# Causal masks from matmuls into the scan, one product for each row of 1/rms, and another place for the last pair of scores

**Profiler page.** The page is one execution under the profiler, slowest core; times in us unless marked ns, Lnnn a source line. Parts: engine busy times, 40 slices in busy tenths (PEclk is TensorE's granted clock), DMA queues, the critical chain, the costliest instruction groups (busy, mean ns, idle before and its releaser), DMA issues.

```text
span 267.0 us, 4215 instructions; the slowest of 8 cores (266.2 to 267.0 us)
## 1 busy us (share of the span) xinstructions
PE 260.1 (97%) x1655; PEld 227.4 (85%) x1655; DVE 185.5 (69%) x319; ACT 140.7 (53%) x217; POOL 34.2 (13%) x62
## 2 busy tenths in 40 slices
PE   8999999999999999999999999999999999999991
PEld 8888888899977877868799999989988988999880
DVE  1765443696799999987300659497886896878853
ACT  3765483825016667738620852582665357545732
POOL 1104400547080000031400030000000000000000
PEclk9999999999999999999999999999999999999999
DMA  6999999979501524119999599919999999994002
GB/s 124 323 239 280 294 329 309 323 222 267 170 16 65 157 79 160 36 52 295 283 347 304 185 231 319 321 76 279 314 328 308 312 330 343 329 302 148 2 0 79
DMA packets 19044, 59.30 MB, mean 222 GB/s; under 512 B 2000, under 2 KB 4432, under 8 KB 18384
## 3 DMA queue, kind: packets, MB, share of 16 engines
q1 hardware_dynamic: 18736, 58.75, 70.7%
q10 hardware_dynamic: 288, 0.27, 0.3%
HBM read 58.49 MB, written 0.52 MB: 221 GB/s over the span
## 4 chain that ended last, share of the span: by engine, by line
PE 97%; ACT 1%; issue 0%; DVE 0%; POOL 0%; DVEq 0%; ACTq 0%; POOLq 0%
PE psum L583 39%; PE psum L589 16%; PE psum L820 15%; PE psum L653 7%; PE psum L789 6%; PE psum L749 3%; PE psum L596 3%; PE psum L710 3%; PE psum L685 2%; PE psum L849 1%; PE psum L697 1%; PE psum L731 0%; PE psum L621 0%; PE psum L688 0%; PE psum L885 0%
## 5 line engine op out<-in xcount | busy, mean ns | idle before, releaser
L1302 DVE TENSOR_TENSOR val_lo<-val_raw,val_hi 128x1024 fp32r<-128x1024 f32 (+1 forms) x24 | 26.0, 1133 | 26.4 <-ACT val_hi L1064 26.4
L820 PE MATMUL psum<-x1g,gate_w 128*128 128x130 f32 x352 | 41.3, 275 | 0.0
L820 PEld LDWEIGHTS psum<-x1g,gate_w 128*128 128x128 f32 x352 | 40.6, 191 | 0.4
L583 PE MATMUL psum<-w_hi,x_hi 128*128 128x512 f32 x64 | 26.1, 407 | 0.0
L583 PE MATMUL psum<-w_hi,x_lo 128*128 128x512 f32 x64 | 25.0, 391 | 0.0
L583 PE MATMUL psum<-w_lo,x_hi 128*128 128x512 f32 x64 | 25.0, 390 | 0.0
L589 PE MATMUL psum<-x_lo,w_hi 128*128 128x512 f32 x64 | 24.9, 389 | 0.0
L589 PE MATMUL psum<-x_hi,w_lo 128*128 128x512 f32 x64 | 24.9, 389 | 0.0
L589 PE MATMUL psum<-x_hi,w_hi 128*128 128x512 f32 x64 | 24.5, 391 | 0.0
L1064 ACT ACTIVATE val_hi<-val_raw 128x1024 fp32r<-128x1024 f32 (+1 forms) x24 | 21.6, 976 | 0.0
L1273 DVE TENSOR_TENSOR_SCAN keep<-keep 128x1024 f32<-128x1024 f32 (+1 forms) x9 | 20.3, 2256 | 0.2 <-ACT keep L981 0.2
(11 more groups left out here) (177 smaller groups left out, 513.6 us busy)
## 6 DMA issues: line engine op xcount, KB each, us to landing
gate_w<-in_gate_w SPq DMA_DIRECT2D x22, 512.0 KB, 10.5
val_raw<-in_val_w SPq DMA_DIRECT2D x5, 2048.0 KB, 14.4
own_w<-in_own_w SPq DMA_DIRECT2D x10, 512.0 KB, 14.9
down_raw_a<-in_down_w SPq DMA_DIRECT2D x10, 512.0 KB, 7.3
down_raw_b<-in_down_w SPq DMA_DIRECT2D x10, 512.0 KB, 8.5
x_raw<-in_xT SPq DMA_DIRECT2D x16, 256.0 KB, 7.7
wk_raw<-in_wk SPq DMA_DIRECT2D x8, 256.0 KB, 7.8
xn_a<-in_xn SPq DMA_DIRECT2D x4, 512.0 KB, 7.9
```

Source lines behind the costliest of these rows:

```text
L583: ins = mm(dst, lhs[a], rhs[b], start=(first and n == 0), stop=(last and n == 2), **check)
L820: ins = mm(bank[4 + m % 2][:, i * 256:i * 256 + EXT], gate_w[:, (f + i) % TT, k, :], x1g[:, k, :], start=(k == 0 and i == 0), stop=(k == K ...
L1302: tt(val_lo[:, k, 0:n], val_raw[:, g % 2, k, 0:n], val_hi[:, k, 0:n].bitcast(F32), ALU.subtract).then_inc(s["val_low"], 1)
```

**Timings so far.**

| | before |
|---|---|
| time, median of 3 runs | 268.74 us (268.68 to 269.78) |
| profiled execution | 268.85 us, span of the slowest core 267.0 us |
| TensorE matmul (PE) busy | 260.1 us, 97% |
| VectorE (DVE) busy | 185.5 us, 69% |
| ScalarE (ACT) busy | 140.7 us, 53% |
| GpSimd (POOL) busy | 34.2 us, 13% |
| chain that ended last | PE 97%; ACT 1%; all others 0% |
| the only wait of PE in the list of waits | 1.0 us, for the first tile of ones |
| granted clock, mean of each core | 0.994 to 0.999 |

**Task.**

```python
def rmsnorm(x, g):
    y = xf * lax.rsqrt(jnp.mean(xf * xf, axis=-1, keepdims=True) + EPS)
    return (y * g.astype(jnp.float32)).astype(x.dtype)

def stick_breaking_attention(q, k, v):
    """A[t,s] = sigmoid(z_ts) * prod_{s<j<t} (1 - sigmoid(z_tj)), s < t."""
    ...
        z = jnp.einsum("bhqd,bhkd->bhqk", q[:, :, i0:kv], k[:, :, :kv]).astype(jnp.float32) * scale
        mask = s_pos < t_pos
        log_keep = jnp.where(mask, jax.nn.log_sigmoid(-z), 0.0)
        log_stick = lax.cumsum(log_keep, axis=3, reverse=True) - log_keep
        a = jnp.where(mask, jnp.exp(jax.nn.log_sigmoid(z) + log_stick), 0.0)
        outs.append(jnp.einsum("bhqk,bhkd->bhqd", a.astype(v.dtype), v[:, :, :kv]))
```

**Modification.** The nine mask products are gone. In their place the scan takes a second operand: `state = max(state * keep, stop)` from a state of 0, where the stop row is 1 at one column (the query's own) and 0 elsewhere, so that the product starts at 1 there and is 0 to the right of it. GpSimd builds these rows in a tile of its own (`pick`, laid over a tile that is free by then) and sets the last column of the weights to 0. The diagonal tiles of the high and low part share one tile of 64 + 64 partitions, so that one fp32r product makes the row instead of two. The scores of the fourth pair are issued in the middle of the fifth value tile, ahead of the transposes there, instead of before that tile.

```diff
+HALF = P // 2
+PICK = HALO + HKEYS
...
+        unit = consts[:, 1, 0:HALF]
...
-        rstd_hi = sb(ctx, "rstd_hi", [P, TT], F32R)
-        rstd_lo = sb(ctx, "rstd_lo", [P, TT], F32R)
+        rstd_hi = sb(ctx, "rstd_hi", [P, HT], F32R)
+        rstd_two = sb(ctx, "rstd_two", [P, HT, 2], F32R)
+        sb(ctx, "rstd_pad", [P, HT])
...
-            diag = sb(w, "diag", [P, 2, HT, P], F32R)
+            diag = sb(w, "diag", [P, HT, 2, HALF], F32R)
+            sb(w, "diag_pad", [P, HT, P])
...
+        pick = xog[:].rearrange("p k t -> p (k t)")[:, 0:HALO + S]
...
-            nc.gpsimd.tensor_copy(consts_b[:], consts[:]).then_inc(s["ones_set"], 1)
+            nc.gpsimd.tensor_scalar(consts[:, 1, HALF:], consts[:, 2, HALF:], 1.0 / MASK, None,
+                                    ALU.mult).then_inc(s["const_set"], 1)
+            tt(unit, ident[:, 0:HALF], ident[:, HALF:], ALU.add).then_inc(s["const_set"], 1)
...
+            pool.wait_ge(s["const_set"], 5)
+            nc.gpsimd.memset(pick[:, HALO:PICK], 0.0).then_inc(s["const_set"], 1)
+            nc.gpsimd.tensor_copy(pick[:, PICK:], ident).then_inc(s["const_set"], 1)
+            nc.gpsimd.tensor_copy(pick[:, 1:2], consts[:, 1, P - 2:P - 1]).then_inc(s["const_set"], 1)
+            nc.gpsimd.tensor_scalar(pick[:, 0:1], consts[:, 1, P - 2:P - 1], -1.0, 1.0, ALU.mult,
+                                    ALU.add).then_inc(s["const_set"], 1)
+            nc.gpsimd.memset(take[:, :, S - 1:S], 0.0).then_inc(s["at_zero"], 1)
...
+            pool.wait_ge(s["tr_ready"], 2 * (HEADS - 3))
+            nc.gpsimd.memset(take[:, 0, HKEYS - 1:HKEYS], 0.0).then_inc(s["at_zero"], 1)
...
-                for part in range(2):
-                    ins = mm(bank[b], ones_r[:], diag[:, part].rearrange("p t n -> p (t n)"), start=(part == 0),
-                             stop=(part == 1))
-                ins.then_inc(s["row_ready"], 1)
+                mm(bank[b], ones_r[:], diag[:].rearrange("p t c n -> p (t c n)"), start=True,
+                   stop=True).then_inc(s["row_ready"], 1)
...
-                            mm(bank[2 * a + h], queries[rows, p, :], keys[rows, p, cols], start=(n == 0),
-                               stop=(n == 2 and h == 0))
-                for a in range(2):
-                    mm(bank[2 * a + 1][:, BANK - P:], consts_b[:, 0, :], consts_b[:, 1, :],
-                       start=False, stop=True).then_inc(s["z_ready"], 1)
+                            ins = mm(bank[2 * a + h], queries[rows, p, :], keys[rows, p, cols], start=(n == 0),
+                                     stop=(n == 2))
+                            if n == 2 and h == 1:
+                                ins.then_inc(s["z_ready"], 1)
...
-                        mm(bank[h][HROWS * p:HROWS * (p + 1), 0:n], q_halo[:, p, :],
-                           kT[:, p, h * BANK:h * BANK + n], start=True, stop=(h == 0))
-                mm(bank[1][:, HKEYS - BANK - P:HKEYS - BANK], consts_b[:, 0, :], consts_b[:, 2, :],
-                   start=False, stop=True).then_inc(s["z_ready"], 1)
+                        ins = mm(bank[h][HROWS * p:HROWS * (p + 1), 0:n], q_halo[:, p, :],
+                                 kT[:, p, h * BANK:h * BANK + n], start=True, stop=True)
+                ins.then_inc(s["z_ready"], 1)
...
                 pe.wait_ge(s["stick_done"], u + 1)
+                pe.wait_ge(s["at_zero"], 1)
...
-            scores(3)
-            values(4, lambda: transposes(3))
+
+            def scores_and_transposes():
+                scores(3)
+                transposes(3)
+
+            values(4, scores_and_transposes)
             transposes(4)
...
-                A(take[:, u % 4, 0:n], z, ACT.Sigmoid, scale=SCALE)
+                A(take[:, u % 4, 0:n - 1], z[:, 0:n - 1], ACT.Sigmoid, scale=SCALE)
...
-                own.done(nc.vector.tensor_copy(rstd_hi[:, cols], rstd[:, cols]))
-                own.done(tt(rstd_lo[:, cols], rstd[:, cols], rstd_hi[:, cols].bitcast(F32), ALU.subtract))
-                for n, part in enumerate((rstd_hi, rstd_lo)):
-                    ins = tt(diag[:, n], ident.unsqueeze(1).broadcast_to([P, HT, P]),
-                             part[:, cols].bitcast(F32).unsqueeze(2).broadcast_to([P, HT, P]), ALU.mult)
-                ins.then_inc(s["diag_ready"], 1)
+                own.done(nc.vector.tensor_copy(rstd_hi[:], rstd[:, cols]))
+                upper, lower = slice(0, HALF), slice(HALF, P)
+                for c, rows in enumerate((upper, lower)):
+                    own.mark(nc.vector.tensor_copy(rstd_two[upper, :, c], rstd_hi[rows, :].bitcast(F32)))
+                    own.mark(tt(rstd_two[lower, :, c], rstd[rows, cols], rstd_hi[rows, :].bitcast(F32),
+                                ALU.subtract))
+                own.wait()
+                tt(diag[:], unit.unsqueeze(1).unsqueeze(1).broadcast_to([P, HT, 2, HALF]),
+                   rstd_two[:].bitcast(F32).unsqueeze(3).broadcast_to([P, HT, 2, HALF]),
+                   ALU.mult).then_inc(s["diag_ready"], 1)
...
-            dve.wait_ge(dma["consts"][0], 16)
+            dve.wait_ge(s["const_set"], 5)
...
-                own.done(nc.vector.tensor_tensor_scan(back, back, back, 1.0, ALU.mult, ALU.bypass))
+                stop = pick[:, HALO:][:, ::-1] if u < HEADS else pick[:, 0:n]
+                if u == 0:
+                    dve.wait_ge(s["const_set"], 9)
+                own.done(nc.vector.tensor_tensor_scan(back, back, stop, 0.0, ALU.mult, ALU.max))
```

More of the change, by code:

```diff
@@ L219, in build @@
         x1sq = xog
+        pick = xog[:].rearrange("p k t -> p (k t)")[:, 0:HALO + S]
         down_raw = [down_raw_a[:, 0, :], down_raw_a[:, 1, :], down_raw_b[:, 0, :], down_raw_b[:, 1, :]]
         names = """x_high x_low w_high w_low k_step k_ready k_read k_high k_low q_high q_low
-            squared var_ready root_ready rstd_ready ones_rounded diag_ready row_ready row_read ones_set own_scaled own_ready own_read sig_done u_done halo_set conv_ready
-            pool_mean job_ready z_ready z_read stick_done tr_ready tr_read halo_placed
+            squared var_ready root_ready rstd_ready ones_rounded diag_ready row_ready row_read const_set own_scaled own_ready own_read sig_done u_done halo_set conv_ready
+            pool_mean job_ready z_ready z_read stick_done tr_ready tr_read at_zero halo_placed
             ln_centred ln_folded ln_squared ln_scaled ln_affine swish_done
@@ L235, in build @@
         dma = {}
-        for name, slots in (("vecs", 1), ("consts", 1), ("gains", 1), ("small", 2), ("x", X_SLOTS),
+        for name, slots in (("vecs", 1), ("consts", 1), ("gains", 1), ("small", 1), ("x", X_SLOTS),
                             ("wk", KT), ("wv", W_SLOTS), ("xn", TT), ("own", OWN_SLOTS), ("wout", KT),
@@ L424, in _ @@
             load("small", 0, pw[:], io["conv_pw"])
-            load("small", 1, pool_bd[:], io["pool_bd"])
+            load("small", 0, pool_bd[:], io["pool_bd"])
             def load_gate(f):
@@ L493, in _ @@
             tt = nc.gpsimd.tensor_tensor
[L494 to L497, removed]
+            nc.gpsimd.memset(eps[:], EPS).then_inc(s["const_set"], 1)
+            nc.gpsimd.memset(ones[:], 1.0).then_inc(s["const_set"], 1)
+            nc.gpsimd.memset(q_halo[:], 0.0).then_inc(s["const_set"], 1)
+            pool.wait_ge(s["const_set"], 2)
             nc.gpsimd.tensor_copy(ones_r[:], ones[:]).then_inc(s["ones_rounded"], 1)
@@ L515, in _ @@
             pool.wait_ge(s["own_read"], NOWN)
-            pool.wait_ge(s["ones_set"], 3)
+            pool.wait_ge(s["const_set"], 5)
[5 more added lines that the diff above has]
+            nc.gpsimd.memset(take[:, :, S - 1:S], 0.0).then_inc(s["at_zero"], 1)
             for a in range(2):
@@ L591, in key_product @@
                           stop=(k == KT - 1 and a == 1))
-            pe.wait_ge(s["ones_set"], 2)
+            pe.wait_ge(s["const_set"], 2)
             for _ in range(WARM_STEPS):
@@ L676, in scores @@
                     pe.wait_ge(s["own_read"], NOWN)
-                    pe.wait_ge(s["ones_set"], 4)
                 else:
@@ L721, in pool_maps @@
                 pe.wait_ge(s["pool_mean"], 4)
-                pe.wait_ge(dma["small"][1], 16)
+                pe.wait_ge(dma["small"][0], 32)
                 mm(side_bank(f"POOL{i}"), pool_bd[:, i, :], win_a[:, i, PTAIL - EXT:],
@@ L728, in pointwise @@
                 pe.wait_ge(s["swish_done"], 2)
-                pe.wait_ge(dma["small"][0], 16)
+                pe.wait_ge(dma["small"][0], 32)
                 for k in range(2):
@@ L936, in _ @@
             act.dma_start(gains[:], io["gains"]).then_inc(dma["gains"][0], 16)
-            act.wait_ge(s["ones_set"], 1)
+            act.wait_ge(s["const_set"], 1)
             warm_up(ACT.Sqrt)
@@ L1286, in _ @@
             dve.wait_ge(s["stick_done"], HEADS + 1)
+            dve.wait_ge(s["at_zero"], 2)
             dve.wait_ge(s["tr_ready"], 2 * (HEADS - 2))
```

**Effect.** Change in run time: -0.22%.

| | before | after |
|---|---|---|
| time, median of 20 executions each | 269.19 us | 268.77 us |
| ratio after to before | | 0.9978 (95% interval 0.9968 to 0.9988) |
| the same comparison again, with other runs | 268.91 us | 268.02 us, ratio 0.996 (0.9947 to 0.9974) |
| slowest core of the profiled execution | 267.0 us | 266.9 us |

The kernel is faster, by 0.2% in the first comparison and 0.4% in the second. The forecast was 0.47%, or 1.26 us. The ratios leave out executions in a second, slower state of the chip, in which cores show a lower granted clock, while the medians keep them (4 of the 20 after and 1 of the 20 before; without them 268.58 and 269.19 us).

The account below looks back on a forecast made before the run. TensorE, 97% of the chain that ended last, was taken as the bound. Rows 0.46, masks 0.6, and halo's mask with one switch fewer 0.2 sum to 1.26 us: 268.74 - 1.26 = 267.5 us, range 266.7 to 268.6.

Parts of the forecast that it names:

- What bounds it: TensorE bounds the kernel, 97% of the chain that ended last; distances between its starts count, if VectorE's scans stay ahead.
- The rows: On TensorE, each of the two rows of 1/rms loses one 512-column product of 0.23 us: 0.46 us saved.
- The masks: Between a pair's scores and the second value product: removal saves 0.09 to 0.28 us, taken as 0.15, 0.6 for four.
- the halo's mask and one switch fewer: On TensorE, the halo's mask removed and one switch fewer around the moved scores: about 0.2 us saved together.
- The move: Fourth pair's scores come half a value tile later, 2.8 us; one switch fewer there shares about 0.2 us with the halo's mask.
- any wait for the head before: At the fourth pair's scores: issuing them 2.8 us later also removes such a wait; no separate saving given.
- VectorE's chain: VectorE shouldn't notice the later scores, as the sigmoid ends 4.0 us before its scan; the scan stays at 2.29 us.
- the strongest case against it: Max in the scan's feedback costs half again: 9 us on VectorE's chain, kernel about 273 us; slower overall given 0.07.
- GpSimd's new fills: GpSimd's fills for the scan's second operand lie off the path; no cost was put in the sum.

**Why the prediction was right in its direction and too large in its size.**

The change gains 0.87 us on TensorE's path (medians of eight cores, stage by stage): 0.47 from the two rows of 1/rms and 0.40 from the scores with their masks. It measured as a ratio of 0.9978 (0.9968 to 0.9988) in one comparison and 0.996 (0.9947 to 0.9974) in another. The prediction was 1.26 us off 268.74, so 267.5 us, with a range up to 268.6; the measured medians are 268.77 against 269.19 before, and 268.02 against 268.91. The main cause of the shortfall: a pair's masks were worth 0.08 us and not 0.15, since the longer distances on the way out of the scores stay when the masks go.

1. **What bounds it: right.** The prediction said that TensorE is nearly the whole chain and that distances between its starts count. All gains are such distances. Stages without an edit kept their length within 0.02 us.

2. **The rows: right.** It took one 512-column product for 0.23 us, so 0.46 for two. With that edit alone in the kernel before, the two stages that hold the rows went from 8.67 to 8.43 and from 20.17 to 19.93 us, and the kernel from 268.91 to 268.49 us, ratio 0.9984 (0.9973 to 0.9996).

3. **The masks: the mechanism right, the term mis-sized, and this is the step that failed.** The prediction read two prices off the trace of the kernel before, 0.28 us a pair if the scores could be left at the pace of neighbours and 0.09 if the way out costs what the way in costs, took 0.15 between them, and added 0.2 for the halo's mask and one switch fewer: 0.8 us in all. Neither the 0.15 nor the 0.2 was worked out from the trace. The second price was the true one. After the change the last scores and the second value product are 0.66 us apart, against 0.74 with masks, 0.08 less. Issuing every mask twice cost only 0.11 us a pair. With the two halves of a pair's scores issued apart, no product added, TensorE took 0.83 us more for two extra ways in and two out, 0.41 each. The step into or out of the scores, products of 64 rows that run two at a time, makes two distances of 0.32 to 0.34 us out of 0.23, whether or not masks follow. The masks had sat in the shadow of that step: 4 x 0.08 = 0.32 us in a stage that went from 46.04 to 45.66 us, about 0.04 more in the order around the moved scores, and the rest within the scatter. The halo's mask was worth 0.02 us: 0.07 us went with it, and 0.05 came back, as the transposes behind it then take 0.93 instead of 0.88 us. The Trainium skill, "TensorEngine Tiling (Array Packing)", section "Tiling Modes", says that changing the tiling mode, not just the tile, drains TensorE. These traces fit that: the longer distances, 0.32 to 0.34 us, stand wherever 128-row and 64-row products meet, and where products of one kind follow each other it is 0.23. But one of 0.31 us stands also behind the first value product after transposes, where both have 128 rows, so the change of rows isn't the only thing that lengthens a distance, and no run took the rows by themselves.

4. **The move: its part in the sum too large, its true part in half a sentence.** The prediction gave the moved scores a share of the 0.2 us and said in passing that they also lose "any wait for the head before". That was nearly their whole worth. With the masks removed and the scores in their old place the stage stayed at 46.05 to 46.15 us and the ratio was 1.0001 (0.9991 to 1.0010): TensorE came early to the fourth pair and lost 0.36 us waiting for ScalarE to read the sixth head, which in turn had waited for VectorE's chain of scans. With the move alone the stage was 46.03 to 46.07 us, no gain either. With both it is 45.66 us. In the kernel before, ScalarE had ended 0.08 us ahead of those scores (102.50 against 102.58), and where TensorE does wait it starts 0.05 us behind ScalarE; so there were about 0.03 us of room, and what three pairs saved, 0.24 us, was lost there.

5. **VectorE's chain: right on the scan, not on the fills.** The prediction left the scan at 2.29 us and expected the later scores not to be noticed. The scan with max and the second tile takes 2.28 us, and it starts 2.7 us after its sigmoid. So the strongest case against it, a dearer scan and 273 us, didn't occur. But the prediction also put GpSimd's new fills off the path. In every kernel with them VectorE's first scan starts 0.13 us later (10.20 us behind the first value product instead of 10.07), as the convolution's updates ahead of it take 8.40 instead of 7.85 us. With the masks gone and the scores in their old place that made up 0.12 of the 0.36 us lost. In the changed kernel it costs nothing, as the fourth pair's scores come 2.4 us after ScalarE is done. How the fills lengthen VectorE's work stays open. The Trainium skill, "DVE: opcode table, instruction layouts, handler registers and perf-mode slots", section "Datapath and trigger behaviour", says that the scan sends its previous result back to an earlier stage and runs at half throughput for it. The traces fit: the scan of 1024 columns takes 2.28 to 2.29 us, with bypass or max as its second operation, and the elementwise product of 1023 columns 1.22 us.

6. **From the path to the time.** The metric is the slowest of eight cores, and cores differ by more than the gain: the first key product starts at 6.53 to 7.91 us before and at 6.57 to 8.76 us after, by when the first load of x lands. In the profiled execution after, the core that started at 8.76 us ended last, at 266.9 us, hardly below the 267.0 of before, while the median core fell from 266.75 to 265.8 us. In the second comparison the mean core fell by 0.88 us, from 266.55 to 265.67. That the first ratio lies 0.1% above that of the path may be the scatter of the starts, but this isn't shown: for the same changed kernel the mean core took 265.90 us in the first comparison and 265.67 in the second, so that set was longer on all cores in the mean, and why stays open.

**What to carry to other kernels.**

Price a short instruction by the distance between its neighbours with it and without it, and look in the same trace for a switch of the same kind without it; if the switch has a price of its own, the instruction may hide in it, and the lower price is the one to sum. Before counting a gain on the busiest engine, look at what ends just ahead of each of its starts (0.08 us here): a gain ahead of such a place is lost unless that work is moved too, and the two edits must be judged together, as each alone measured nothing here. Small work on an engine off the path can still make another engine's chain start later: look for it at the first link of that chain. With eight cores that start 1 to 2 us apart, compare stages between fixed instructions; the slowest core of a single execution can't show a gain of 0.9 us.

**What the runs showed of the hardware.**

- A way from 128-row products to two concurrent 64-row products and back costs about 0.4 us in both directions together (0.83 us for two), though all products are of 512 columns.
- The same 18 updates on VectorE took 7.85 us, and 8.40 us in the kernels in which GpSimd's fills come at that time, while the product just before them took 1.09 and 0.69 us.
- A second pair of bf16 masks, 128 columns each, adds 0.12 us between starts when it follows a first.
- A core that starts early need not end early. In the kernel before, core 2 made its first key product at 6.53 us, 1.4 us before core 5, and waited 0.76 us in the own columns, where the profile names no releaser; that stage took 21.16 us against 20.17 on the others. The own weights, which are loaded at that time and took a median of 16.5 us from issue to landing on this core and 14.9 on core 5, are the likely cause; no run tried it. The timeline of PE, core 2 in the kernel before:

```profile
55.49 2.34 PE L653 MATMUL psum<-xog,own_w 128*128 128x160 f32 x16
58.58 1.60 PE L653 MATMUL psum<-xog,own_w 128*128 128x160 f32 x10 [0.76 <-issue]
```
